# A 64-row tile in two TensorE passes, whole output blocks, and residuals added through PSUM in a hybrid encoder layer

### Which function is being tuned?

```python
h = rms_norm(x, g_pre_mix)
q, k, v, logf, gate_b, cu = project(h, w_in, b_f)
o_attn = attn_fn(q, k, v, logf).reshape(b, t, ATTN_DIM)
yc, conv_state = short_conv(cu, conv_prev, conv_w)
o_conv = gate_b * yc
merged = jnp.concatenate([rms_norm(o_attn, g_attn_out), rms_norm(o_conv, g_conv_out)], axis=-1)
x = x + rms_norm(merged @ w_o, g_post_mix)
h2 = rms_norm(x, g_pre_mlp)
m = jnp.square(jax.nn.relu(h2 @ w_up)) @ w_down
x = x + rms_norm(m, g_post_mlp)
```

### What was edited?

Three places are edited. The sample tile's key/value projection uses a stationary operand of 128 columns, the high parts of 64 rows beside their rests, for two passes (weights high, weights' rest), so that PSUM holds two halves of 64 partitions; ScalarE copies the second half to SBUF, VectorE adds the first half, and the keys and values are scaled from there. The second group of output projection blocks runs block by block. At the end VectorE scales all blocks; for five of them TensorE adds `x2` and the scaled block into PSUM by identity matmuls and ScalarE copies them out, VectorE adds the other three; GpSimd has no part in it, and ScalarE's queue issues two of the eight stores.

```diff
@@ -65,7 +65,7 @@
 IN_SLOTS, IN_LO_SLOTS, RAW_SLOTS, W_SLOTS = 3, 9, 4, 6
 IN_BANK = [(i + 3) % 4 for i in range(IN_TILES)]
 IN_LO_SLOT = [i % IN_LO_SLOTS for i in range(IN_TILES)]
-Y_POOL = 3
+Y_TURNED = 5
 WARM_UP, WARM_GAP = 16, 16
 ADDS = KB - 2
 FIRST_UP = 4
@@ -218,6 +218,7 @@
         at_conv = r.at
         zc, cu, yc = (r.take(n, [P, 2, NX]) for n in ("zc", "cu", "yc"))
         o_conv, o_sq = (r.take(n, [P, CJ, NX]) for n in ("o_conv", "o_sq"))
+        s_rows = Region(at_conv, 2 * TILE).take("s_rows", [DEC, WC])
         r = Region(at_x, size_x)
 
 
@@ -279,6 +280,7 @@
 
         bank = [ctx.enter_context(nc.psum_tensor(f"bank{i}", [P, 512], F32)) for i in range(8)]
         TURN, AUX = bank[6], bank[7]
+        Y_BANK = [bank[2], bank[4], bank[7], bank[0], bank[1]]
 
         def rows_of(t):
             return P if t < RT else DEC
@@ -453,11 +455,11 @@
                     sp.dma_start(x2[:, :, :], xc_d).then_inc(sem("xc_loaded"), 16)
                 load_late(e)
 
-            for k in (3, 0, 4, 5, 1, 6, 2, 7):
-                if k < Y_POOL:
-                    sp.wait_ge(sem("y_pool_done"), k + 1)
+            for k in (0, 1, 5, 3, 6, 7):
+                if k < Y_TURNED:
+                    sp.wait_ge(sem("y_out"), k + 1)
                 else:
-                    sp.wait_ge(sem("y_done"), k - Y_POOL + 1)
+                    sp.wait_ge(sem("y_done"), k - Y_TURNED + 1)
                 sp.dma_start(y_d[:, k, :], mix[:, k, :]).then_inc(sem("y_stored"), 16)
             sp.wait_ge(sem("y_stored"), 16 * KB)
             sp.wait_ge(sem("kn_stored"), 16 * (GROUPS + 1))
@@ -562,13 +564,6 @@
             add_squares(xsq_sum, "xsq", "x2_sq_done", 0, 0)
             add_squares(sq_sum, "sq", "mix_squared", KB, ADDS)
 
-            pool.wait_ge(sem("last_rms"), 1)
-            pool.wait_ge(sem("mix_done"), 2 * KB)
-            for k in range(Y_POOL):
-                pool.tensor_tensor(mix[:, k, :], mix[:, k, :], r2[:, :], ALU.mult).then_inc(sem("y_pool_scaled"), 1)
-                pool.wait_ge(sem("y_pool_scaled"), k + 1)
-                pool.tensor_tensor(mix[:, k, :], mix[:, k, :], x2[:, k, :], ALU.add).then_inc(sem("y_pool_done"), 1)
-
         @block.scalar
         def _(act):
             def rows_first(t):
@@ -584,6 +579,22 @@
                 act.activation(xn[0:n, :], xn[0:n, :], ACT.Square, scale=D ** -0.5, accum_out=ssq[0:n, t:t + 1]).then_inc(sem("ssq_done"), 1)
                 act.wait_ge(sem("ssq_done"), t + 1)
                 act.activation(std[0:n, t:t + 1], ssq[0:n, t:t + 1], ACT.Sqrt, bias=eps[0:n, :]).then_inc(sem("std_done"), 1)
+
+            def sample_rest_rows():
+
+                act.wait_ge(sem("kv_multiplied"), RT + 1)
+                for c in range(3):
+                    act.activation(s_rows[:, c * WP:(c + 1) * WP], bank[c][DEC:2 * DEC, 0:WP], ACT.Copy).then_inc(sem("s_rest_out"), 1)
+
+            def sample_key_rows():
+
+                act.wait_ge(sem("rstd_done"), RT + 1)
+                act.wait_ge(sem("key_turned"), RT - 1)
+                act.wait_ge(sem("kn_stored"), 16 * GROUPS)
+                act.wait_ge(sem("s_rows_added"), 2)
+                for half in range(2):
+                    cols = slice(half * AD // 2, (half + 1) * AD // 2)
+                    act.activation(kn[0:DEC, RT % 2, cols], s_rows[:, cols], ACT.Copy, scale=rstd[0:DEC, RT:RT + 1]).then_inc(sem("kn_done"), 1)
 
             def key_rows(t):
 
@@ -633,7 +644,11 @@
                     in_first(0)
                 if t and t + 2 <= RT:
                     rows_first(t + 2)
-                key_rows(t)
+                if t < RT:
+                    key_rows(t)
+                else:
+                    sample_rest_rows()
+                    sample_key_rows()
                 if t == 0:
                     rows_first(2)
                 if t + 1 <= RT:
@@ -846,6 +861,12 @@
                         late_first(e)
             act.wait_ge(sem("mix_summed"), 2)
             act.activation(std_r[:, :], bank[3][:, 0:N], ACT.Sqrt, bias=eps[:, :]).then_inc(sem("mix_std_done"), 1)
+            for k in range(Y_TURNED):
+                act.wait_ge(sem("y_added"), k + 1)
+                act.activation(mix[:, k, :], Y_BANK[k][:, 0:N], ACT.Copy).then_inc(sem("y_out"), 1)
+            for k in (2, 4):
+                act.wait_ge(sem("y_out"), k + 1)
+                act.dma_start(y_d[:, k, :], mix[:, k, :]).then_inc(sem("y_stored"), 16)
 
         @block.vector
         def _(dve):
@@ -861,7 +882,8 @@
             def rows_rest(t):
                 n = rows_of(t)
                 dve.wait_ge(sem("xt_hi_done"), t + 1)
-                dve.tensor_tensor(xt_lo[:, t % 2, :, 0:n], xt[:, t % 2, :, 0:n], xt_hi[:, t % 2, :, 0:n].bitcast(F32), ALU.subtract).then_inc(sem("xt_lo_done"), 1)
+                rest = xt_lo[:, t % 2, :, 0:n] if t < RT else xt_hi[:, t % 2, :, DEC:2 * DEC]
+                dve.tensor_tensor(rest, xt[:, t % 2, :, 0:n], xt_hi[:, t % 2, :, 0:n].bitcast(F32), ALU.subtract).then_inc(sem("xt_lo_done"), 1)
 
             def wkv_rest(k):
                 dve.wait_ge(sem("wkv_hi_done"), k + 1)
@@ -883,6 +905,20 @@
                 dve.scalar_tensor_tensor(fz[0:n, t * HEADS:(t + 1) * HEADS], b[2][0:n, AD - cut:WP], scale, b_f[0:n, :], ALU.mult, ALU.add).then_inc(sem("f_done"), 1)
                 dve.wait_ge(sem("kn_done"), 2 * t + 1)
                 dve.tensor_scalar(dst[:, 0:cut], b[1][0:n, AD - WP:WP], scale, None, ALU.mult).then_inc(sem("v_done"), 1)
+
+            def sample_value_rows():
+
+                scale = rstd[0:DEC, RT:RT + 1]
+                for c in range(3):
+                    dve.wait_ge(sem("s_rest_out"), c + 1)
+                    cols = slice(c * WP, (c + 1) * WP)
+                    dve.tensor_tensor(s_rows[:, cols], bank[c][0:DEC, 0:WP], s_rows[:, cols], ALU.add).then_inc(sem("s_rows_added"), 1)
+                dve.wait_ge(sem("s_rows_added"), 3)
+                dve.wait_ge(sem("rstd_done"), RT + 1)
+                dve.scalar_tensor_tensor(fz[0:DEC, RT * HEADS:], s_rows[:, 2 * AD:], scale, b_f[0:DEC, :], ALU.mult, ALU.add).then_inc(sem("f_done"), 1)
+                for half in range(2):
+                    cols = slice(half * AD // 2, (half + 1) * AD // 2)
+                    dve.tensor_scalar(vals_s[0:DEC, 0, cols], s_rows[:, AD + cols.start:AD + cols.stop], scale, None, ALU.mult).then_inc(sem("v_done"), 1)
 
             dve.memset(assq[:, QT:QT + 1], 0.0).then_inc(sem("assq_set"), 1)
             rows_rest(0)
@@ -896,7 +932,8 @@
             for t in range(RT + 1):
                 if t and t + 2 <= RT:
                     rows_rest(t + 2)
-                value_rows(t)
+                if t < RT:
+                    value_rows(t)
                 if t == 0:
                     rows_rest(2)
                 if t + 1 <= RT:
@@ -983,7 +1020,9 @@
                 dve.scalar_tensor_tensor(ncum[0:DEC, RT, :], AUX[0:DEC, 3 * GH:3 * GH + HEADS], -1.0, before_s[0:DEC, CB, :], ALU.mult, ALU.subtract).then_inc(sem("ncum_done"), 1)
                 dve.scalar_tensor_tensor(ncum[:, RT + 1:, :], sum_cols(CB, 3 * GH + HEADS), -1.0, before_s[:, 0:CB, :], ALU.mult, ALU.subtract).then_inc(sem("ncum_done"), 1)
 
-            for i in range(IN_SLOTS):
+            in_rest(0)
+            sample_value_rows()
+            for i in range(1, IN_SLOTS):
                 in_rest(i)
             for i in range(IN_TILES):
                 if i == 6:
@@ -1164,11 +1203,12 @@
             dve.wait_ge(sem("mix_std_done"), 2)
             dve.reciprocal(r2[:, :], std_r[:, :]).then_inc(sem("last_rms"), 1)
             dve.wait_ge(sem("last_rms"), 1)
-            for k in range(Y_POOL, KB + 1):
+            dve.wait_ge(sem("mix_done"), 2 * KB)
+            for k in range(KB + 1):
                 if k < KB:
                     dve.tensor_tensor(mix[:, k, :], mix[:, k, :], r2[:, :], ALU.mult).then_inc(sem("y_scaled"), 1)
-                if k > Y_POOL:
-                    dve.wait_ge(sem("y_scaled"), k - Y_POOL)
+                if k > Y_TURNED:
+                    dve.wait_ge(sem("y_scaled"), k)
                     dve.tensor_tensor(mix[:, k - 1, :], mix[:, k - 1, :], x2[:, k - 1, :], ALU.add).then_inc(sem("y_done"), 1)
 
         @block.tensor
@@ -1176,10 +1216,11 @@
 
             def project(t, k):
 
-                n, s, b = rows_of(t), t % 2, bank[3 * (t % 2):3 * (t % 2) + 3]
-                for a, (x, w) in enumerate(((xt_hi, wkv_hi), (xt_hi, wkv_lo), (xt_lo, wkv_hi))):
+                s, b = t % 2, bank[3 * (t % 2):3 * (t % 2) + 3]
+                passes = ((xt_hi, wkv_hi), (xt_hi, wkv_lo), (xt_lo, wkv_hi)) if t < RT else ((xt_hi, wkv_hi), (xt_hi, wkv_lo))
+                for a, (x, w) in enumerate(passes):
                     for c in range(3):
-                        mm = pe.matmul(b[c][0:n, 0:WP], x[:, s, k, 0:n], w[:, k, c * WP:(c + 1) * WP], start=(k == 0 and a == 0), stop=(k == KB - 1 and a == 2))
```

(49 more changed lines are left out.)

### What did one profiled run look like?

One profiled execution on the slowest core, in us unless ns is written; L12 is line 12 of the kernel. 1 busy time (PEld: TensorE's weight loads), 2 busy tenths in 40 slices (PEclk: granted clock), 3 DMA queues, 4 the chain that ended last, 5 costly groups with the idle time before them and its releaser, 6 DMA issues.

```text
span 614.8 us, 10128 instructions; the slowest of 8 cores (610.5 to 614.8 us)
## 1 busy us (share of the span) xinstructions
PE 577.8 (94%) x4051; PEld 551.1 (90%) x4051; DVE 312.0 (51%) x606; ACT 304.9 (50%) x527; POOL 107.6 (17%) x109
## 2 busy tenths in 40 slices
PE   5999999999999999999799997989999999999991
PEld 5999999999999999877587886989999999999991
DVE  3434331121121058636788887657976664433505
ACT  4642522242242176454778887645975664434410
POOL 0030000000000020122766851332000000000003
PEclk8999999999999999999799998999999999999996
DMA  8953235223222179304412305832675655564402
GB/s 232 320 180 123 73 101 187 69 78 130 85 61 64 65 218 247 125 1 138 138 69 94 113 15 204 287 114 69 203 242 178 190 182 173 175 209 166 138 1 70
DMA packets 25718, 84.93 MB, mean 138 GB/s; under 512 B 4932, under 2 KB 6116, under 8 KB 24392
## 3 DMA queue, kind: packets, MB, share of 16 engines
q1 hardware_dynamic: 24904, 83.10, 42.0%
q0 software_dynamic: 768, 1.18, 0.7%
HBM read 82.01 MB, written 2.26 MB: 137 GB/s over the span
## 4 chain that ended last, share of the span: by engine, by line
PE 75%; DVE 9%; ACT 6%; POOL 5%; issue 2%; DMA 2%; SPq 0%; DVEq 0%; POOLq 0%; ACTq 0%
PE bank L1182 31%; PE bank L1414 31%; PE bank L1263 5%; POOL v_hl L523 2%; POOL k_hl L519 2%; DVE p_hl L1050 2%; DMA par_c<-par 1%; PE bank L1194 1%; DMA in_raw<-wt 1%; DVE v_hl L1031 1%; DVE w_lo L1058 1%; PE bank L1329 1%; PE bank L1309 1%; DVE hm_lo L1139 1%; PE bank L1295 1%
## 5 line engine op out<-in xcount | busy, mean ns | idle before, releaser
L1058 DVE TENSOR_TENSOR w_lo<-raw,w_hi 128x1024 fp32r<-128x1024 f32 x68 | 83.5, 1240 | 53.3 <-ACT w_hi L732 53.0
L1182 PE MATMUL bank<-wkv_hi,xt_hi 128*128 128x344 f32 (+1 forms) x408 | 88.4, 325 | 6.4 <-DVE wkv_lo L868 5.1
L1182 PE MATMUL bank<-wkv_lo,xt_hi 128*128 128x344 f32 (+1 forms) x408 | 87.0, 322 | 0.0
L1182 PE MATMUL bank<-wkv_hi,xt_lo 128*128 128x344 f32 (+1 forms) x408 | 86.5, 321 | 0.0
L864 DVE TENSOR_TENSOR xt_lo<-xt_s,xt_hi 128x1024 fp32r<-128x1024 f32 (+1 forms) x17 | 20.3, 1194 | 121.0 <-ACT xt_hi L579 121.0
L732 ACT ACTIVATE w_hi<-raw 128x1024 fp32r<-128x1024 f32 x68 | 70.9, 1055 | 18.4 <-PE bank L1414 16.4
L1182 PEld LDWEIGHTS bank<-wkv_hi,xt_hi 128*128 128x128 f32 (+1 forms) x408 | 67.6, 187 | 7.3 <-DVE wkv_lo L868 5.3
L579 ACT ACTIVATE xt_hi<-xt_s 128x1024 fp32r<-128x1024 f32 (+1 forms) x17 | 17.6, 1032 | 108.5 <-PE bank L1182 103.1
L1182 PEld LDWEIGHTS bank<-wkv_lo,xt_hi 128*128 128x128 f32 (+1 forms) x408 | 68.5, 187 | 0.5
L1182 PEld LDWEIGHTS bank<-wkv_hi,xt_lo 128*128 128x128 f32 (+1 forms) x408 | 67.7, 186 | 0.5
L519 POOL TENSOR_TENSOR k_hl<-keys,k_hl 64x512 fp32r<-64x512 f32 x32 | 41.1, 1299 | 37.2 <-ACT k_hl L708 36.7
(11 more groups left out here) (250 smaller groups left out, 1053.2 us busy)
## 6 DMA issues: line engine op xcount, KB each, us to landing
raw<-wt SPq DMA_DIRECT2D x68, 512.0 KB, 4.5
xt_s<-xt SPq DMA_DIRECT2D x16, 512.0 KB, 5.8
xn_s<-xn SPq DMA_DIRECT2D x16, 512.0 KB, 4.8
in_raw<-wt SPq DMA_DIRECT2D x16, 512.0 KB, 10.8
wkv_raw<-wkv SPq DMA_DIRECT2D x8, 516.0 KB, 12.3
score_a<-ncum_scratch SPq DMA_DIRECT2D x3, 1024.0 KB, 4.9
score_b<-ncum_scratch SPq DMA_DIRECT2D x3, 1024.0 KB, 5.5
score_c<-ncum_scratch SPq DMA_DIRECT2D x2, 1024.0 KB, 5.3
```

Of the source, the lines that this page charges most:

```text
L1058: dve.tensor_tensor(w_lo[e % W_SLOTS][:, :, :], raw_tile(e)[:, :, :], w_hi[e % W_SLOTS][:, :, :].bitcast(F32), ALU.subtract).then_inc(sem( ...
L1182: mm = pe.matmul(b[c][0:n, 0:WP], x[:, s, k, 0:n], w[:, k, c * WP:(c + 1) * WP], start=(k == 0 and a == 0), stop=(k == KB - 1 and a == 2))
```

### How fast was the old version?

| what | value |
|---|---|
| median of three runs | 616.43 us (616.15 to 628.83) |
| the profiled execution: its own time | 616.62 us |
| its span on the slowest core (core 4) | 614.8 us (cores: 610.5 to 614.8) |
| PE / DVE / ACT / POOL busy | 577.8 / 312.0 / 304.9 / 107.6 us |
| mean granted TensorE clock, cores | 0.978 to 0.987 |
| chain that ended last | PE 75%, DVE 9%, ACT 6%, POOL 5%, issue 2%, DMA 2% |

### What did the forecast say?

TensorE was taken to bound the key/value and output projections, and the scale-add-store chain the end; 3.75 - 0.75 + 1.0 + 2.6 = 6.6 us less, 616.4 to 609.8 us, range 607.3 to 612.6.

### Did it help?

New time over old: 0.9887, so faster.

The changed kernel took 609.9 us against 617.0 us (medians of four runs each); the ratio is 0.9887, 95% interval 0.9865 to 0.9910. The forecast was 609.8 us, range 607.3 to 612.6. The spans of the eight cores were 605.4 to 607.6 us, before 610.5 to 614.8. One remark for all that follows: ratios are taken over undisturbed executions and spans over cores with a mean granted clock above 0.975, since in some executions of most kernels, in all four of the one with the new end alone, some cores stood lower (that one has no ratio for this reason).

The account below looks back on a forecast made before the run.

Parts of the forecast that it names:

- The sample tile, 3.75 us less: Key/value projection's sample tile: two passes of 24 matmuls instead of three, 0.157 us each, take 3.75 us away.
- 0.75 us lost behind it: Behind the sample tile, ScalarE's longer chain up to the second weight split delays TensorE's second tile; 0.75 us lost.
- The output projection, 1.0 us less: Output projection: blocks finish 2.9 us apart, so GpSimd's sums of squares are ready for TensorE; 1.0 us less.
- The end, 2.6 us less: Program end: without GpSimd, eleven VectorE operations at 0.38 us end near 609.1 instead of 611.73; 2.6 us less.
- The rival: Gap behind sample tile halves the clock (5 us), end additions on TensorE 2 us slower; about 617.5 us, no own chance.

### Why was the prediction right, and where its steps missed?

**The main cause.** The time fell by about 7 us (ratio 0.9887) because three separate stretches of the critical path became shorter and nothing behind them took it back: one third of the sample tile's matmuls is gone (72 to 48, 11.29 to 7.57 us), TensorE no longer waits 1.03 us for GpSimd's sum of squares in the output projection, and the last scalings and additions run without GpSimd (from the last sum to the end 12.74 to 10.16 us). Made alone in the kernel before, the three parts lowered a core's mean span by 2.8, 0.6 and 2.7 us, 6.1 together, against 6.3 for the whole change. The forecast of 6.6 us less had these three causes. That the sum came so close is in part luck: an opening of the key/value projection that was 0.7 us shorter was not in it, and 0.3 us of the output projection and 0.2 us behind the sample tile did not come.

**The sample tile, 3.75 us less: right.** 24 matmuls at 0.157 us were forecast; the time from the transposes before the tile to those behind it fell from 11.71 to 7.99 us on all eight cores, 3.72 us. A stationary side of 128 columns instead of 64 cost no more, 0.158 us a matmul against 0.157.

**0.75 us lost behind it: the mechanism right, the size 0.96 us, and one link not seen.** The forecast followed ScalarE's chain (weight split, three copies, VectorE's additions, two key copies, turned keys, second weight split) and let TensorE wait for its end. The second tile began 6.15 us behind the last prompt tile's transposes instead of 5.19, on every core. Of the wait, 0.37 us stands ahead of the sample's own transposes, which need the turned keys of the tile before out of their bank, and 0.51 us ahead of the second tile. The forecast had only the second. That it is ScalarE's order was shown: with turned keys and weight split ahead of the key copies the tile began after 5.30 us. What was not foreseen is that this does not help: the sample's key store then goes out 0.4 us later and landed 7.0 to 8.1 us after its issue, VectorE waited for it (2.6 to 3.6 us), TensorE waited up to 0.8 and then 0.5 us for the weights' rests that VectorE makes, and the input projection took 66.3 instead of 65.8 us. That the store causes these waits is read from one trace and was not tested by itself.

**The output projection, 1.0 us less: right for a core at a given clock, 0.7 us in the mean.** The wait for the sum of squares is gone, as the last blocks now finish 2.9 us apart and GpSimd adds between them. The stage was 31.5 or 32.9 us before and is 30.5 or about 31.8 us now; which one a core gets depends on whether its granted clock falls at the start of the stage (0.55 against 1.00 over 3.6 us, that is, mostly 1.2 against 2.4 GHz; 19 matmuls against 31), and five cores instead of three had the fall in the profile after. This looks like chance: with the blocks in the order of before 11 of 24 cores had it, with the new order 18 of 32 (three and four traces). The forecast spoke of one core and did not see that this spread is wider than its term. With the new block order alone the kernel took 0.9993 of the time (0.9975 to 1.0010), no visible difference.

**The end, 2.6 us less: the sum right, two of its parts wrong.** Measured were 2.58 us, 2.5 to 2.75 on each core. The forecast let VectorE's operations, each near 0.97 us beside GpSimd (0.89 apart), take 0.38 without it; they went to 0.34 apart, and VectorE's part took 2.9 us less (6.79 to 3.87). It also let the last stores start and land as before: here 0.4 us was given back, as the program ended 3.5 us behind the last addition instead of 3.1; SyncE's eight stores had landed in 1.7 to 1.9 us, and its six now took 1.8 to 3.0. That the two misses cancel is luck. And it did not say how much each part of the new end brings: with all sixteen operations on VectorE, no GpSimd, nothing on TensorE or ScalarE and one store queue, the end takes 10.7 us, so 2.0 of the 2.6 us come with GpSimd's removal. Of these, 1.2 us is VectorE's pace (6.79 to 5.59 us), and 0.8 us is that the last store is issued with the last addition and no longer 0.8 us behind it. TensorE's additions, ScalarE's copies and the second queue together add 0.5 us, the second queue alone 0.1 to 0.4 us.

**The rival: neither of its halves came.** It said that the gap behind the sample tile halves the clock through the next tiles and that the additions on TensorE are slower than those that they replace. The granted clock was 1.00 through the stretch behind the sample tile, with the two new waits in it, and TensorE's identity matmuls kept up with VectorE's scalings (the last ended at 603.2 us, the seventh scaling at 602.7).

**Open.** The key/value projection is 4.25 us shorter in the mean, 0.5 us more than its last tile explains. The rest lies in its opening, from the first matmul to the transposes of the first tile: 24.9 us before and 24.2 us after in the mean, but 23.1 to 25.6 us on single cores of these two kernels. Over all kernels run, the four with the two passes have means of 24.2 to 24.5 us, the four without 24.7 to 24.9. The change edits nothing in the work of these tiles, and whether this is chance stays open.

### What carries over to other kernels?

Where VectorE and GpSimd share a burst of operations with two SBUF inputs each, look at the spacing of VectorE's operations with and without GpSimd beside it: here one engine alone (16 operations at 0.34 us) beat the two together (10 and 6, at 0.89 us). Look also at the order in which one queue issues the stores: blocks that are ready can stand behind blocks that are not, and the last store was issued 0.8 us behind the last addition here. Handing five additions to TensorE on top of that took 1.7 us more from VectorE's part (5.59 to 3.87) but only 0.5 us from the end, because the stores then came closer together and landed later (the last one 1.85 us after its issue with VectorE alone, 2.8 us with TensorE and the second queue). A tile with half the rows can hold the two parts of a split operand side by side and save a pass; the cost is a longer way out of PSUM, and that way has to be followed to the engine that releases the next tile and to the stores that it delays. A wait removed from the chain is worth what the next wait behind it leaves: move one link and look for the next.

### What did the runs show of the hardware that was not expected?

After the same idle time of 1.65 us, TensorE's granted clock over the next 3.6 us was 1.00 on one core and 0.55 on another of the same execution, which made 1.4 us in that stage (31.5 against 32.9 us); the kernel's time is that of the slowest core, and a saving of 1.0 us in this stage alone was not seen in it (0.9993). A store of 16 KB issued from GpSimd's queue among weight loads landed 5.5 to 8.1 us after its issue, where the eight stores of the prompt's keys from the same queue, 64 KB each, took 1.9 us in the median earlier in the program.
